# Setup and first norm in one stage, with the loads and the latent features reordered

### What does this kernel compute?

```python
silu_c = jax.nn.silu(c)
silu_cc = jax.nn.silu(c_ctx)
sh1l, sc1l, g1l, ... = jnp.split(silu_c @ ada_w[0] + ada_b[0], 6, axis=-1)
sh1c, sc1c, g1c, ... = jnp.split(silu_cc @ ada_w[0] + ada_b[0], 6, axis=-1)
h_lat = rmsnorm(x, norm1_w[0]) * (1.0 + sc1l) + sh1l
h_ctx = rmsnorm(ctx, norm1_w[0]) * (1.0 + sc1c) + sh1c
o_ctx, o_lat = ssd_mixer(h_ctx, h_lat, ssd_in_w[0], ...)
...
```

### Which lines change?

The separate setup stage is gone; its work is in the prologue. ScalarE now loads the two condition vectors first (turned by one small transpose), then the modulation biases and the first 128 parameter rows; SyncE loads the other parameter rows after the token rows of the contexts. SyncE issues the first modulation chunk, the four latent tiles, the next three modulation chunks, and then the two context tiles. Norms are made for the latents first and for the contexts later, VectorE shares the scaling of rows with ScalarE, and the 16 feature groups run as 8 of latents, then 8 of contexts (before: 4, 4, 4, 4). GpSimd splits the weights of the "dt" product in the prologue, and 11 idle products at the head of the third stage are gone.

```diff
--- before.py
+++ after.py
@@ -133,9 +133,9 @@
         hi, lo = self.part(self.hi, m, ks, cols), self.part(self.lo, m, ks, cols)
         pool.tensor_tensor(lo, views[k][:, ks, cols], hi, ALU.subtract).then_inc(self.low_p, 1)
 
-    def cut(self, pool, blocks, views):
-
-        for m in range(len(blocks)):
+    def cut(self, pool, blocks, views, done=0):
+
+        for m in range(done, len(blocks)):
             self.cut_high(pool, blocks, views, m)
             pool.drain()
             self.cut_low(pool, blocks, views, m)
@@ -292,7 +292,7 @@
 
 
...
-    ("c", 8), ("c_ctx", 8), ("norm1_w", 16), ("norm2_w", 16), ("ssd_norm_w", 16), ("g_mix_pre_2", 8),
+    ("norm1_w", 16), ("norm2_w", 16), ("ssd_norm_w", 16), ("g_mix_pre_2", 8),
...
-def setup(env):
...
-    def prepare(self, pool):
+    def prepare(self, pool, made):
         pool.memset(self.cond, 0.0)
         pool.tensor_copy(self.pick, self.env.ident[:, 0:2])
         pool.drain()
-        pool.tensor_copy(self.cond[:, :, 0:2], self.env.cond[:])
         for j in range(1, 4):
             pool.tensor_tensor(self.pick, self.pick, self.env.ident[:, 32 * j:32 * j + 2], ALU.add)
             pool.drain()
+        pool.wait_ge(made, 1)
+        pool.tensor_copy(self.cond[:, :, 0:2], self.env.cond[:])
         pool.drain().then_inc(self.ready, 1)
 
...
+    nc, ins, ps, ring = env.nc, env.ins, env.ps, env.ring_
     x, (hh, hl) = env.x0, hT
     mc = lambda q, u, k: env.modc[:, q, u, k:k + 1]
-    groups = [(o, m, u, k) for a in (0, 4) for o, m, u in ((0, LAT, 0), (LAT, CTX, 1)) for k in range(a, a + 4)]
+    groups = [(o, m, u, k) for o, m, u in ((0, LAT, 0), (LAT, CTX, 1)) for k in range(KD)]
+    tiles = -(-sum(n for _, n in PARAM_ROWS) // P)
     with Stage(env, base) as st:
         mod = Modulate(env, st, [(0, c) for c in (0, 2, 1, 3)], (4, 5))
         whole = st.sb("features", [P, 4, HALF])
         junk = st.sb("squares", [P, D])
         ss, rstd = st.sb("mean_square", [P, NT]), st.sb("rstd", [P, NT])
+        rows, given = st.sb("param_rows", [P, tiles, P]), st.sb("condition_rows", [16, P])
+        x_in = [st.sem(f"latent_rows{i}_in") for i in range(NL)] + [env.x0_in]
+        given_in, first_in, rest_in = st.sem("conditions_in"), st.sem("first_params_in"), st.sem("params_in")
+        ident_s, clear_s, given_turned, cond_s = st.sem("identity_made"), st.sem("rows_cleared"), st.sem("conditions_turned"), st.sem("conditions_made")
+        params_turned = st.sem("params_turned")
         squared, eps_in, rooted, inverse = st.sem("squared"), st.sem("eps_in"), st.sem("rooted"), st.sem("rstd_ready")
-        scaled, turned, out, high, low = (st.sem("rows_scaled"), st.sem("turned"), st.sem("features_out"), st.sem("high_parts"),
-                                          st.sem("low_parts"))
+        scaled_a, scaled_v = st.sem("rows_scaled_by_act"), st.sem("rows_scaled_by_dve")
+        turned, out, high, low = st.sem("turned"), st.sem("features_out"), st.sem("high_parts"), st.sem("low_parts")
+        first, rest = [], []
+        a = 0
+        for name, n in PARAM_ROWS:
+            env.col_at[name] = a
+            lines = flat_rows(ins[name])
+            done = 0
+            while done < n:
+                k = min(n - done, P - a % P)
+                (first if a < P else rest).append((lines[done:done + k, :], a // P, a % P, k))
+                a += k
+                done += k
         at = [mod.end(i) for i in range(mod.n)]
         block = st.block()
 
         @block.sync
         def _(sp):
-            mod.start(sp)
+            def rows_to(i):
+                sp.dma_start(x[:, i, :], env.xin[i]).then_inc(x_in[min(i, NL)], 16)
+
+            ring.load_to(sp, 1)
+            for i in range(NL):
+                rows_to(i)
+            ring.load_to(sp, SLOTS + 1)
+            for i in range(NL, NT):
+                rows_to(i)
+            sp.wait_ge(clear_s, 1)
+            for lines, t, r, k in rest:
+                sp.dma_start(rows[r:r + k, t, :], lines).then_inc(rest_in, 16)
+            sp.dma_start(env.dtb[:], ins["ssd_dt_bias"].rearrange("a b c -> a (b c)").partition_broadcast(P)).then_inc(rest_in, 16)
             ring.load_to(sp, len(ring.ends) + SLOTS)
+            sp.wait_ge(rest_in, 16 * (len(rest) + 1))
 
         @block.gpsimd
         def _(pool):
-            mod.prepare(pool)
+            pool.memset(env.ident[:], 0.0)
+            pool.memset(rows[:, tiles - 1, :], 0.0).then_inc(clear_s, 1)
+            pool.drain()
+            pool.affine_select(out=env.ident[:], in_=env.ident[:], compare_op=ALU.not_equal, fill=1.0,
+                               base=0, pattern=[[-1, P]], channel_multiplier=1)
+            pool.drain().then_inc(ident_s, 1)
+            mod.prepare(pool, cond_s)
+            pool.memset(env.ones[:], 1.0)
+            for m in range(4):
+                pool.memset(env.tri[:, m, :], 1.0)
+            for m in range(2):
+                pool.memset(env.mask_b[:, m, :], 0.0)
+            pool.drain()
+            for m, (op, mul, step) in enumerate([(ALU.is_ge, -1, 1), (ALU.is_ge, 1, -1),
+                                                 (ALU.is_gt, 1, -1), (ALU.is_gt, -1, 1)]):
+                pool.affine_select(out=env.tri[:, m, :], in_=env.tri[:, m, :], compare_op=op, fill=0.0,
+                                   base=0, pattern=[[step, P]], channel_multiplier=mul)
+            pool.tensor_copy(env.ident_b[:], env.ident[:])
+            for m, (mul, step) in enumerate([(-1, 1), (1, -1)]):
+                pool.affine_select(out=env.mask_b[:, m, :], in_=env.mask_b[:, m, :], compare_op=ALU.is_ge, fill=-1e30,
+                                   base=0, pattern=[[step, P]], channel_multiplier=mul)
+            pool.iota(env.iota[:], pattern=[[1, 16]], base=1, channel_multiplier=0,
+                      allow_small_or_imprecise_dtypes=True)
+            pool.memset(env.zero[:], 0.0)
             for n, (o, m, u, k) in enumerate(groups):
+                if n == 4:
+                    ring.cut_ahead(pool, [(slice(0, KD), slice(0, 2 * H))])
                 pool.wait_ge(out, n + 1)
                 pool.tensor_copy(hh[:, k, o:o + m], whole[:, n % 4, 0:m]).then_inc(high, 1)
 
@@ -665,79 +635,134 @@
                 o, m, u, k = groups[n]
                 if n >= 4:
                     pe.wait_ge(out, n - 3)
-                pe.wait_ge(scaled, (o + m) // P)
+                if u == 0:
+                    pe.wait_ge(scaled_a, 2)
+                pe.wait_ge(scaled_v, 2 * u + 2)
                 for j in range(o // P, (o + m) // P):
                     a = j * P - o
                     tr = pe.transpose(ps[:, n % 4, a:a + P], x[:, j, k * P:(k + 1) * P], env.ident[:])
                 tr.then_inc(turned, 1)
 
-            keep_busy(pe, env, 7, 4)
-            for i in range(2):
-                mod.products(pe, i, at[i])
-                keep_busy(pe, env, 7, (11, 1)[i])
-                mod.sums(pe, i)
-                keep_busy(pe, env, 7, 1)
-                mod.turn(pe, i)
+            pe.wait_ge(ident_s, 1)
+            pe.wait_ge(given_in, 32)
+            pe.transpose(ps[:, 6, 0:16], given, env.ident[0:16, 0:16]).then_inc(given_turned, 1)
+            pe.wait_ge(first_in, 16 * len(first))
+            pe.transpose(ps[:, 0, 0:P], rows[:, 0, :], env.ident[:]).then_inc(params_turned, 1)
             keep_busy(pe, env, 7, 3)
+            mod.products(pe, 0, at[0])
+            mod.sums(pe, 0)
+            mod.turn(pe, 0)
             for n in range(4):
                 turn(n)
+            keep_busy(pe, env, 7, 6)
+            mod.products(pe, 1, at[1])
+            mod.sums(pe, 1)
+            keep_busy(pe, env, 7, 1)
+            mod.turn(pe, 1)
+            for n in range(4, 8):
+                turn(n)
+            keep_busy(pe, env, 7, 2)
             mod.products(pe, 2, at[2])
-            for n in range(4, 6):
-                turn(n)
             mod.sums(pe, 2)
-            for n in range(6, 8):
-                turn(n)
+            mod.turn(pe, 2)
             keep_busy(pe, env, 7, 4)
-            mod.turn(pe, 2)
             mod.products(pe, 3, at[3])
             mod.sums(pe, 3)
+            keep_busy(pe, env, 7, 1)
             mod.turn(pe, 3)
+            pe.wait_ge(rest_in, 16 * (len(rest) + 1))
+            for t in range(1, tiles):
+                tr = pe.transpose(ps[:, 6, (t + 1) * P:(t + 2) * P], rows[:, t, :], env.ident[:])
+            tr.then_inc(params_turned, 1)
             for n in range(8, len(groups)):
                 turn(n)
             keep_busy(pe, env, 7, 9)
 
         @block.scalar
         def _(act):
-            for i in range(NT):
-                act.wait_ge(env.x0_in, 16 * NT)
+            def square(i):
                 act.drain()
                 act.activation(junk, x[:, i, :], ACT.Square, scale=float(D) ** -0.5, accum_out=ss[:, i:i + 1]).then_inc(squared, 1)
-            act.wait_ge(eps_in, 1)
-            act.activation(rstd, ss, ACT.Sqrt).then_inc(rooted, 1)
```

(107 more changed lines are left out.)

### What does the profiler show before the change?

One profiled execution on the slowest core, in us unless ns is written; L12 is line 12 of the kernel. 1 busy time (PEld: TensorE's weight loads), 2 busy tenths in 40 slices (PEclk: granted clock), 3 DMA queues, 4 the chain that ended last, 5 costly groups with the idle time before them and its releaser, 6 DMA issues. The chain is left out here.

```text
span 3333.1 us, 42397 instructions
## 1 busy us (share of the span) xinstructions
PE 3144.6 (94%) x17015; PEld 2039.0 (61%) x17015; DVE 1348.2 (40%) x2159; ACT 969.4 (29%) x2178; POOL 846.4 (25%) x595
## 2 busy tenths in 40 slices
PE   7999999999879999999899799988999999899998
PEld 4778887778733333347687333333877647678887
DVE  2118876885321111115874221213637744343321
ACT  3111214764212121214463101012343322432211
POOL 4333333860001101032401000001433104334442
PEclk9999999999989999999999899999999999999999
DMA  6444455533299999974204999998213134132230
GB/s 222 164 169 140 152 174 179 181 133 114 90 390 403 394 403 394 403 285 159 104 2 171 393 421 421 421 421 341 85 67 115 67 114 145 56 128 101 76 144 27
DMA packets 271951, 697.26 MB, mean 209 GB/s; under 512 B 15920, under 2 KB 62860, under 8 KB 269452
## 3 DMA queue, kind: packets, MB, share of 16 engines
q1 hardware_dynamic: 263104, 672.32, 52.7%
q0 software_dynamic: 6528, 16.78, 2.0%
q10 hardware_dynamic: 2124, 5.46, 0.4%
HBM read 647.30 MB, written 47.22 MB: 208 GB/s over the span
## 5 line engine op out<-in xcount | busy, mean ns | idle before, releaser
L748 PE MATMUL ps<-h_parts,weights_high 128*128 128x512 f32 (+3 forms) x2560 | 738.0, 373 | 4.7 <-PEq L267 3.6
L134 POOL TENSOR_TENSOR weights_low<-ring,weights_high 128x1024 fp32r<-128x1024 f32 (+1 forms) x205 | 500.2, 2443 | 676.7 <-ACT weights_high L127 665.3
L748 PEld LDWEIGHTS ps<-h_parts,weights_high 128*128 128x128 f32 (+2 forms) x2560 | 461.2, 188 | 108.6 <-issue 16.2
L748 PE MATMUL ps<-h_parts,weights_low 128*128 128x512 f32 (+2 forms) x1280 | 475.6, 372 | 0.0
L2423 PE MATMUL ps<-area 128*64 128x512 f32 (+1 forms) x1728 | 298.6, 595 | 0.2
L748 PEld LDWEIGHTS ps<-h_parts,weights_low 128*128 128x128 f32 (+1 forms) x1280 | 240.1, 188 | 45.8
L2423 PEld LDWEIGHTS ps<-area 128*64 128x64 f32 (+1 forms) x1728 | 87.9, 123 | 195.2 <-issue 195.2
L127 ACT ACTIVATE weights_high<-ring 128x1024 fp32r<-128x1024 f32 x133 | 138.8, 1053 | 233.8 <-PE ps L748 215.1
L2638 PE MATMUL ps<-area 128*64 128x512 f32 x832 | 186.8, 601 | 17.4 <-DMA ring<-in_moe_w 8.1
L748 PE MATMUL ps<-weights_high,h_parts 128*128 128x512 f32 x608 | 196.1, 398 | 0.5 <-DVE h_parts L3738 0.5
L1214 DVE SCALAR_TENSOR_TENSOR area<-area,param_columns 128x772 f32<-128x772 f32 x128 | 182.2, 1424 | 10.3 <-issue 0.9
(11 more groups left out here) (531 smaller groups left out, 4859.9 us busy)
## 6 DMA issues: line engine op xcount, KB each, us to landing
area<-in_moe_w SPq DMA_DIRECT2D x106, 2048.0 KB, 24.0
ring<-in_moe_w SPq DMA_DIRECT2D x51, 2048.0 KB, 24.3
weight_parts<-in_moe_w SPq DMA_DIRECT2D x34, 2048.0 KB, 24.8
ring<-in_ada_w SPq DMA_DIRECT2D x24, 2048.0 KB, 8.6
ring<-in_ssd_in_w SPq DMA_DIRECT2D x12, 2048.0 KB, 7.9
ring<-in_w_in SPq DMA_DIRECT2D x11, 2048.0 KB, 7.8
ring<-in_w_ffn_in SPq DMA_DIRECT2D x10, 2048.0 KB, 7.8
area<-x_dram SPq DMA_DIRECT2D x12, 1024.0 KB, 7.5
```

The costliest lines, as they stand in the source:

```text
L134: pool.tensor_tensor(lo, views[k][:, ks, cols], hi, ALU.subtract).then_inc(self.low_p, 1)
L748: mm = pe.matmul(out, a, b, start=start and n == 0, stop=stop and n == 2)
```

### What were the times without the change?

| what | value |
|---|---|
| time, median of 3 runs | 3334.46 us (3334.15 to 3336.24) |
| time of the profiled execution | 3335.15 us |
| span of the profiled execution | 3333.1 us |
| busy share of PE, DVE, ACT, POOL | 94%, 40%, 29%, 25% |
| PE busy from 0 to 15 us; 20 to 70 us | 0 us; 43.40 us, idle products counted |
| granted TensorE clock, each stretch from 0 to 100 us | 1.00 |

### What did the forecast say?

The prediction took the first "dt" product's start as the bound, TensorE being busy from 68.12 us on; moving it to near 62 us gives 6 us, so 3328.4 us, range 3322.5 to 3333.0.

### Did it help?

The edit hardly moved the run time (+0.16%).

The changed kernel is a little slower: 3341.8 us (median; 3338.04 to 3347.05) against 3336.68 us (3333.19 to 3341.1) of the kernel before on the same chips, a ratio of 1.0016 with a 95% interval of 1.001 to 1.0022. The profiled execution has a span of 3337.7 us (before: 3333.1) and a mean granted clock of 0.981 (before: 0.986).

What follows compares the result with a forecast made beforehand.

Steps and rivals of the forecast that it cites:

- the last modulation columns: Merged setup and prologue stage: final modulation products on TensorE, forecast at about 49.5 us against 54.6 before.
- the last low part: End of the merged stage, VectorE's final low part of the context groups: forecast to end near 61 us, before 62.12.
- the sum up to "dt": Head: modulation columns at about 49.5 us, about 11.5 us to low part's end near 61, "dt" near 62.
- idle gaps lower TensorE's granted clock: First projections: with small loads queued until 20 us, the strongest way to end slower, about 3342 us; chance of slower 0.10.
- small loads: Kernel start: 15 instead of 20 parameter loads before the first products, issued by about 6.5 us, landing some 6 us later.
- The first modulation products: Front of the head on TensorE: forecast to start near 13.8 us instead of 23.13, most of these 9 us spent again.
- the twelve groups and the contexts' scaling: After the last modulation columns: twelve groups left instead of eight, contexts' scaling ahead on VectorE, about 11.5 us.
- The split of the weights ahead: GpSimd splits "dt" weights in the prologue: "dt" starts about 0.8 us after the last low part, worth 5.2 us.
- every microsecond won ahead of "dt" should reach the end: Behind the head: later stages follow "dt" in a fixed order, so the head's 6 us should show in full.

### Why was the prediction wrong?

**The main cause: a low clock in the rebuilt stage.** The forecast was 3328.4 us, 6 us less than before; the kernel came out 0.16% slower (3341.8 against 3336.68 us). Forecast was that the first "dt" product, the small product that opens the third stage, would start near 62 us. It started at 68.34 (68.73 in a second trace, before: 68.12), because the granted clock, 1.00 in all of the head before, falls to 0.50 in three stretches of the new stage. With idle products put into the waits of that stage, and six instead of nine at its end, the clock stayed at 1.00, "dt" started at 62.45 us, and the kernel was faster than before, ratio 0.9988 (0.9979 to 0.9997), where the changed kernel had 1.0011 on the same chip. Of the 5.9 us between these two starts 3.0 lie ahead of the last modulation columns (54.4 against 51.5 us) and 2.9 between the last low part and "dt" (3.2 against 0.3 us). Some 0.8 us of them belong to the three idle products fewer, as an estimate: nine took 4.05 us in the kernel before, so begun at 58.89, as the six were, they would have ended at 62.94, and "dt" followed the last of nine by 0.3 us. So the low clock takes about 5 us of the head, most of the forecast gain of 6. The loss against the kernel before lies behind the head: there the changed kernel takes 3269.4 us, the kernel before 3265.0.

**The step that failed** is the sum up to "dt": last modulation columns at 49.5 us, 11.5 us more to the last low part, 0.8 us more to "dt". It used the durations of the kernel before, all taken at a clock of 1.00, for a stage whose waits are longer and hold fewer idle products: 3 in setup, 34 in the prologue and 11 ahead of "dt" before, 26 in the merged stage after. That could be read off the diff. The forecast named "idle gaps lower TensorE's granted clock" as its strongest way to lose, with about 3342 us, but only for the first projections and together with small loads that land at 20 us; to every way of ending over 0.2% slower it gave 0.10. (To a time within 0.2% of before, where the kernel came out, it gave 0.47.) The loads landed at 11.9 us; the gaps alone were enough. The clock fell within the merged stage, not in the first projections, where it was 0.98 from 65.5 to 76 us.

The Trainium skill's page "TensorE: Matmul & The Clock Gate", section "What's actually happening", says that a gate passes full or half the clock by how busy the array has been, and that one kernel meets it at different points from run to run. The traces agree: only 1.00 and 0.50 are granted, and the same stage reached its first "dt" product at 68.34, 68.73 and 70.31 us in three executions.

**Point by point.** The first modulation products were forecast for 13.8 us and came at 14.85: the small loads landed in time, but three idle products at the start took 2.73 us. The last modulation columns were forecast for 49.5 us and came at 54.4; with the clock held at 51.5, so 3 us of the 5 are the clock's. From there to the last low part 11.5 us were forecast and 10.7 measured, with or without the clock: the twelve groups and the contexts' scaling were sized rightly. "dt" was to start 0.8 us after the last low part and started 3.2 us after it, because nine idle products at half the clock ran longer than the low parts. Leaving out seven of them let it start at 66.27 us, but its products then ran at half the clock until 70 us, and 0.17 us was left. That "dt" comes so near the forecast 62 us once the clock is held (62.45) is partly luck: the columns were still 2.0 us late, and the two terms behind them 0.8 and 0.5 us shorter than forecast.

**The split of the weights ahead was worth what was forecast, in the head:** alone in the kernel before it let "dt" start at 62.62 us, 5.5 us earlier (forecast: 5.2).

**A second step failed: that every microsecond won ahead of "dt" should reach the end.** With the split alone "dt" came 5.5 us earlier, and the kernel measured 0.9999 (0.999 to 1.0008) of before; 5.5 us would be 0.9984. Behind the head the stretch from the first "dt" product to the end took 3261.8 to 3278.9 us in nine executions, with nearly the same work. (The lowest is that of the fastest of eleven executions of its kernel, 4.1 us below their median, the highest that of the slowest of eight, 4.5 us above.) One part of this is shown: where blocks of instructions fall. Each execution loads 64 KB of router weights twice, for the first and for the second expert layer, which makes 18 such loads. Beside five of them a block of instructions is loaded, and VectorE then waits 1.70 to 2.53 us for the weights; for the 13 others it waits 0.32 to 0.65. In the changed kernel the block falls on the first of the two loads, in both traces, and VectorE waits 1.6 us longer than before. With 16 tiny idle products in place of four whole ones (some 48 TensorE instructions more, in about the same time), that wait was gone, a block fell on the second load instead, and the ratio was 1.0032. With the split alone a block fell on the second load too (1.72 instead of 0.34 us), which is 1.4 of the 5.5 us that were lost. So about 1.6 us of the slowdown is an accident of counting. How one block holds up the load is not shown. The Trainium skill's page "Runtime: NRT & Kernel Launch", section "Instruction fetch mechanics", says that each engine's instructions are streamed in blocks of 16 KiB over a DMA queue of its own, at a cost that is mostly hidden; the one packet of 0.02 MB in the trace agrees with the size, and here the cost is not hidden: a load beside it pays.

**What stays open:** the idle products that held the clock also moved the blocks of instructions, so the time at the end does not measure the clock alone. 5.9 us at the head and 1.6 us at the router make 7.5 us, and the changed kernel and that with the clock held to the border were 7.2 us apart on one chip (3340.32 and 3333.16). Of the 4.4 us that the changed kernel loses behind the head, the router's wait is 1.6. The rest lies behind that wait, where the changed kernel took 2438.2 us in both traces and the kernel before 2435.5 and 2437.6, so it may be scatter. No run tells why the stretch behind the head differs by up to 17 us between the nine executions: of the 9.5 us between the changed kernel (3269.4) and that with some 48 instructions more (3278.9), the second router's load explains only some 1.4 (VectorE waited 1.70 us for it, and 0.34 in the changed kernel), and 4.5 are by how much the traced execution of the latter is above its median. How long the clock lies low behind 890 us does not explain it: by the clock records of the two traces of the changed kernel 102 and 85 us, and the stretch took 3269.4 and 3269.6.

### What carries over to other kernels?

When a stage is rebuilt, put the idle time of TensorE in the new schedule beside the idle products that are left, before any duration is carried over: durations hold for the clock at which they were taken, and products that compute nothing were worth about 5 us in this head. A gain of a few microseconds at the head of a long program has to be looked for at the end, in more than one trace: here some 48 instructions more moved the waits behind it. Where the clock is already low, cutting idle products from the end of a stage hands the low clock to the products that come next (2.1 us won at the border, 0.17 us left 10 us later); where it was at 1.00, as in the kernel before, 11 idle products ahead of "dt" could go and the clock stayed there.

### What was not expected of the hardware?

A small load is sensitive to the load of a block of instructions beside it: the 64 KB for the first expert layer took 3.9 to 4.3 us instead of 2.3 to 2.5, and where the blocks fall is much the same from one execution of a program to the next (about 897 and 933 us in both traces of the changed kernel, 888.5 and 914.5 us with some 48 instructions more). Executions of the same code differ in the head as well: the first 16 modulation products took 1.92 to 3.09 us in six traces, all behind the same three idle products, while the granted clock was shown as 1.00.
